# The mixing norm of a block made beside the preceding block's values, feed-forward pieces placed by group of scores, w2 tiles loaded in two parts

## The diff under test

It has four parts.

1. *Norm ahead.* In the value stage the norm of block 0 is made first (W_NORM is now spread over this one only), and the `nb` and the eight `nh` of block b+1 stand between the four `v` units of block b, two `nh` a unit, with two pieces a block (W_V 0.5, put in two halves). The load of a sum may stand 20 units ahead instead of 14, with 3 `accr` buffers instead of 2. The load of wqk is written behind the values of block 0.
2. *Weights.* W_LEAD 6 to 4, W_QK 1 to 0.85, W_S2 0.8 to 0.7, W_FIN 1.5 to 1, the weight of `vt` to a quarter of W_V (0.125 from 0.25). W_S goes from 0.5 to 0.95, but is 0 for the second of each four score groups from the sixth on (t = 5, 9, 13).
3. *w2 in two parts.* Each w2 tile is loaded (and, in the first feed-forward, stored back as bf16) as two DMAs of 11 x 128 columns, each with its own semaphores. The first part of tile n stands behind the last `wa` of tile n-2, the second behind the last `wb`; `wa` waits for the first part alone, `wb` for the second.
4. *Norm weights of q and k.* They are held once each (128 columns of `cf`, which shrinks from 801 to 417 columns) and are repeated over the heads by the access pattern of the two multiplications of `qc`.

The diff, cut to its core (the parts of `wb`, of the stores `Bw2` and of POOL's first loads repeat what `Lw2` shows):

```diff
-GAM, COS, SIN, GQK, LBL, GOUT = 0, 24, 152, 280, 792, 800
-NCF = 801
+GAM, COS, SIN, GQK, LBL, GOUT = 0, 24, 152, 280, 408, 416
+NCF = 417
-W_LEAD, W_NORM, W_V, W_QK, W_S2, W_S, W_P2, W_FIN, W_WO = 6.0, 2.0, 0.25, 1.0, 0.8, 0.5, 0.0, 1.5, 0.85
+W_LEAD, W_NORM, W_V, W_QK, W_S2, W_S, W_P2, W_FIN, W_WO = 4.0, 3.0, 0.5, 0.85, 0.7, 0.95, 0.0, 1.0, 0.85
...
     if seq == 0:
-        m += [(("cw", "wv", seq), 0), (("cw", "wqk", seq, 0), 0)]
+        m.append((("cw", "wv", seq), 0))
+    m += lead(norm(("m", seq, 0)), W_NORM)
     for b in range(4):
-        m += lead(norm(("m", seq, b)), W_NORM)
-        for tt in range(4 * b, 4 * b + 4):
-            m.append((("v", seq, tt), W_V))
+        ahead = norm(("m", seq, b + 1)) if b < 3 else []
+        m += [(y, 0) for y in ahead[0:1]]
+        for i in range(4):
+            m.append((("v", seq, 4 * b + i), W_V * 0.5))
+            m += [(y, 0) for y in ahead[1 + 2 * i:3 + 2 * i]]
+            m.append((("gap",), W_V * 0.5))
+        if b == 0 and seq == 0:
+            m.append((("cw", "wqk", 0, 0), 0))
...
-                    m.append((("S", seq, q, 4 + t), W_S))
+                    m.append((("S", seq, q, 4 + t), 0 if t % 4 == 1 and t > 1 else W_S))
...
-        m.append((("vt", seq, tt), W_V))
+        m.append((("vt", seq, tt), W_V * 0.25))
...
-    for kind, halves, depth in (("w13", ("fa", "fb"), 4), ("w2", ("wa", "wb"), 2)):
+    for kind, halves, depth in (("w13", ("fa", "fb"), 4), ("w2", ("wa",), 2), ("w2", ("wb",), 2)):
...
-            put(last[n - depth] if n >= depth else -1, ("L" + kind, n, x[1], x[2]))
+            part = halves.index(x[0]) if kind == "w13" else int(x[0] == "wb")
+            put(last[n - depth] if n >= depth else -1, ("L" + kind, n, x[1], x[2], part))
...
-        at = max(i - 14, sst[key] + 1, nbs[n - 2][0] if n >= 2 else 0)
+        at = max(i - 20, sst[key] + 1, nbs[n - 3][0] if n >= 3 else 0)
...
-        accr = [sb("accr%d" % i, [128, 512], BF16) for i in range(2)]
+        accr = [sb("accr%d" % i, [128, 512], BF16) for i in range(3)]
...
+        half = lambda a, i: a[:, 11 * i:11 * i + 11, :]
...
-                    w.wait_ge(*at(("w2_%d" if ph else "w2p_%d") % (n % 2), n))
+                    w.wait_ge(*at(("w2_%d%d" if ph else "w2p_%d%d") % (n % 2, int(k == "wb")), n))
...
-                    gq = cf[:, GQK:GQK + 512].rearrange("p (h d) -> p h d", d=64)
+                    q4 = qn[tt % 2].rearrange("p (a h d) -> p a h d", a=2, d=64)
+                    r4 = qr[tt % 3].rearrange("p (a h d) -> p a h d", a=2, d=64)
+                    gq = cf[:, GQK:GQK + 128].rearrange("p (a d) -> p a d", d=64).unsqueeze(2).to_broadcast([128, 2, 4, 64])
...
-                    e.tensor_tensor(out=q3[:, :, 0:16], in0=q3[:, :, 0:16], in1=gq[:, :, 0:16], op=ALU.mult).then_inc(*mark("qg", x[1:]))
-                    e.tensor_tensor(out=r3[:, :, 16:64], in0=q3[:, :, 16:64], in1=gq[:, :, 16:64], op=ALU.mult)
+                    e.tensor_tensor(out=q4[:, :, :, 0:16], in0=q4[:, :, :, 0:16], in1=gq[:, :, :, 0:16], op=ALU.mult).then_inc(*mark("qg", x[1:]))
+                    e.tensor_tensor(out=r4[:, :, :, 16:64], in0=q4[:, :, :, 16:64], in1=gq[:, :, :, 16:64], op=ALU.mult)
...
                 elif k == "Lw2" and x[2] > 0:
-                    _, n, ph, d = x
-                    w.wait_ge(*at("pe", last2[n - 2]))
+                    _, n, ph, d, i = x
+                    w.wait_ge(*at("pe", last2[(n - 2, i)]))
...
-                    e.dma_start(out=w2s[n % 2][:, :, :], in_=w2h_d[ph // 2][d].rearrange("p (c m) -> p c m", m=128)).then_inc(
-                        *mark("w2_%d" % (n % 2), n, 16))
+                    e.dma_start(out=half(w2s[n % 2], i), in_=half(w2h_d[ph // 2][d].rearrange("p (c m) -> p c m", m=128), i)).then_inc(
+                        *mark("w2_%d%d" % (n % 2, i), n, 16))
```

More of the change, by code:

```diff
@@ L254, in schedule @@
             i, x = first[n]
-            put(last[n - depth] if n >= depth else -1, ("L" + kind, n, x[1], x[2]))
+            part = halves.index(x[0]) if kind == "w13" else int(x[0] == "wb")
+            put(last[n - depth] if n >= depth else -1, ("L" + kind, n, x[1], x[2], part))
             if x[1] == 0:
-                put(i + 1, ("B" + kind, n, x[2]))
+                put(i + 1, ("B" + kind, n, x[2], part))
     uses = [(i, x) for i, x in enumerate(u) if x[0] in ("wb", "wo")]
@@ L709, in pe_program @@
                     b = open_bank(x)
-                    w.wait_ge(*at("ls%d" % (nbn[x[1]] % 2), x[1]))
-                    e.matmul(psf[b], lhsT=onesb, rhs=accr[nbn[x[1]] % 2][:, :], start=True, stop=True).then_inc(*full(x))
+                    w.wait_ge(*at("ls%d" % (nbn[x[1]] % 3), x[1]))
+                    e.matmul(psf[b], lhsT=onesb, rhs=accr[nbn[x[1]] % 3][:, :], start=True, stop=True).then_inc(*full(x))
                 elif k == "v":
@@ L1356, in sp_program @@
                 elif k == "Bw2":
-                    _, n, d = x
-                    w.wait_ge(*at("w2p_%d" % (n % 2), n))
-                    e.dma_start(out=w2h_d[0][d].rearrange("p (c m) -> p c m", m=128), in_=w2s[n % 2][:, :, :]).then_inc(*mark("sb2_%d" % (n % 2), n, 16))
+                    _, n, d, i = x
+                    w.wait_ge(*at("w2p_%d%d" % (n % 2, i), n))
+                    e.dma_start(out=half(w2h_d[0][d].rearrange("p (c m) -> p c m", m=128), i), in_=half(w2s[n % 2], i)).then_inc(
+                        *mark("sb2_%d%d" % (n % 2, i), n, 16))
                 elif k == "Lr":
```

31 lines of the change are left out of this document (16 added, 15 removed).

## The computation

```
x = x + 1/2 * SwiGLU_1(rms_norm(x))           # w1, w3: 1024 x 2816, w2: 2816 x 1024
h = rms_norm(x); P = h @ W_in                 # attention q, k, v (8 heads of 64) and HGRN q, f, i, g (4 heads of 128)
A = dilated_attention(rope(norm(q) * q_norm), rope(norm(k) * k_norm), v)   # windows (128,1), (512,4), (2048,16)
R = hgrn2(q, f, i) with a norm and a gate     # chunked linear recurrence, state 128 x 128 per head
x = x + concat(A, R) @ W_out
x = x + 1/2 * SwiGLU_2(rms_norm(x))
```

## The kernel as it stood

| | |
|---|---|
| runs (us) | 3106.32, 3100.69, 3502.55; median 3106.32 |
| profiled execution (us) | 3095.85, its slowest core's span 3094.5 |
| spans of the 8 cores (us) | 3078.7 to 3094.5 |
| busy share of the span | PE 88%, ACT 43%, DVE 40%, POOL 19% |
| granted TensorE clock, mean of core 7 | 0.954 |
| mean over the span, DMA | 141 GB/s |

### Its profile

How to read it: one execution, slowest core, us unless ns; L and a number is a source line. 1 busy time by engine, 2 the same in 40 slices (tenths; PEclk the granted TensorE clock), 3 DMA queues, 4 the chain that set the end, 5 groups by cost and what they waited for, 6 DMA issues and landing times.

```text
span 3094.5 us, 46575 instructions; the slowest of 8 cores (3078.7 to 3094.5 us)
## 1 busy us (share of the span) xinstructions
PE 2734.1 (88%) x14892; PEld 1271.2 (41%) x14892; DVE 1230.7 (40%) x1967; ACT 1330.9 (43%) x2196; POOL 588.8 (19%) x952
## 2 busy tenths in 40 slices
PE   5999998798888898898857889889989898999999
PEld 2444443344434444343323345345444343444444
DVE  3434313254454336453233534442555532544311
ACT  4555422344445356363222444453664531555500
POOL 0000043060060113332210501400332321000000
PEclk9999999899999999998888999999999999999999
DMA  7333499637645735746765245235235377311034
GB/s 190 82 76 72 111 244 270 192 102 183 155 96 157 186 85 138 183 128 173 251 219 166 93 123 162 93 106 169 88 108 167 110 250 234 123 35 42 18 131 133
DMA packets 201517, 436.74 MB, mean 141 GB/s; under 512 B 51168, under 2 KB 76896, under 8 KB 199136
## 3 DMA queue, kind: packets, MB, share of 16 engines
q1 hardware_dynamic: 192992, 380.29, 38.7%
q0 software_dynamic: 8288, 53.48, 11.1%
HBM read 402.24 MB, written 102.24 MB: 163 GB/s over the span
## 4 chain that ended last, share of the span: by engine, by line
PE 65%; DMA 11%; ACT 9%; issue 6%; DVE 4%; SPq 3%; POOL 2%; ACTq 0%; DVEq 0%; POOLq 0%
PE psf L692 22%; PE psf L701 12%; DMA x<-xr 5%; PE pso L692 5%; PE psS L692 5%; ACT fe L853 4%; ACT region L853 4%; PE pso L782 3%; PE pso L701 2%; PE psS L701 2%; PE psS L742 2%; PE psS L782 2%; DMA w2s<-w2ah 2%; PE pso L756 1%; DVE region L1069 1%
## 5 line engine op out<-in xcount | busy, mean ns | idle before, releaser
L692 PE MATMUL psf<-region,w13s 128*128 128x512 bf16 x4232 | 1016.5, 392 | 37.9 <-DVE region L1069 29.0
L692 PEld LDWEIGHTS psf<-region,w13s 128*128 128x128 bf16 x4232 | 413.2, 100 | 542.6 <-issue 105.4
L701 PE MATMUL psf<-region,w2s 128*128 128x512 bf16 x2112 | 497.5, 391 | 54.1 <-DMA w2s<-w2ah 24.1
L853 ACT ACTIVATE fe<-fe 128x512 f32<-128x512 f32 x704 | 443.1, 629 | 66.1 <-ACT fe L853 1.8
L853 ACT ACTIVATE region<-psS 128x1024 bf16<-128x1024 f32 (+3 forms) x267 | 218.1, 817 | 319.8 <-PE psS L742 187.3
L701 PEld LDWEIGHTS psf<-region,w2s 128*128 128x128 bf16 x2112 | 206.0, 100 | 315.4 <-issue 94.2
L853 ACT ACTIVATE fe<-psf 128x512 f32<-128x512 f32 x265 | 157.5, 594 | 364.2 <-PE psf L692 364.0
L1034 DVE TENSOR_TENSOR fu<-psf,fe 128x512 f32<-128x512 f32 x265 | 181.6, 685 | 211.2 <-ACT fe L853 210.6
L1038 DVE TENSOR_TENSOR region<-psf,fu 128x512 bf16<-128x512 f32 x264 | 182.6, 692 | 86.6 <-PE psf L692 61.4
L1194 POOL TENSOR_TENSOR acc<-acc,sq 128x512 f32<-128x512 f32 x96 | 112.8, 1175 | 512.4 <-ACT sq L853 511.7
L1045 DVE SCALAR_TENSOR_TENSOR xr<-psf,xr 128x512 f32<-128x512 f32 x96 | 66.3, 691 | 326.9 <-PE psf L701 290.1
(11 more groups left out here) (128 smaller groups left out, 2736.0 us busy)
## 6 DMA issues: line engine op xcount, KB each, us to landing
w13s<-w13bh SPq DMA_DIRECT2D x110, 512.0 KB, 3.6
xr<-x SPq DMA_DIRECT2D x192, 256.0 KB, 5.2
w13s<-w13ah SPq DMA_DIRECT2D x88, 512.0 KB, 4.6
xh<-x SPq DMA_DIRECT2D x160, 256.0 KB, 5.1
x<-xr SPq DMA_DIRECT2D x128, 256.0 KB, 5.9
w2s<-w2bh SPq DMA_DIRECT2D x40, 704.0 KB, 5.2
w2s<-w2ah SPq DMA_DIRECT2D x32, 704.0 KB, 6.6
region<-vd SPq DMA_DIRECT2D x24, 768.0 KB, 8.8
```

The costliest lines, as they stand in the source:

```text
L692: ins = e.matmul(psf[b], lhsT=w13s[n % 4][:, 0 if k == "fa" else 1, kc, :], rhs=rhs, start=(kc == 0), stop=(kc == 7))
L701: ins = e.matmul(psf[b], lhsT=w2s[n % 2][:, c, :], rhs=rhs, start=(c == 0), stop=(c == NFC - 1))
L853: e.activation(out=out, in_=in_, func=func, **kw).then_inc(*done)
```

## A guess before measuring

TensorE was busy 88% of the span, leaving about 360 us to win; terms summing to -114 us took the profiled 3095.85 us to 2982, set at 2988 us for the median of runs; range 2940 to 3050.

## On the chip

Run time went down by 3.0%.

The changed kernel takes **3010.64 us** (the median of 3008.51, 3010.64 and 3311.63), the kernel before 3106.32. The ratio is **0.9697, 95% interval 0.9656 to 0.9739**: 3% faster, about 96 us where 118 were forecast. Of the four large terms attention and the values of sequence 0 came out near their size, the values of sequence 1 at about half and w2 at half to two thirds; the sum had put at nothing a loss of 29 us of waits (queries and keys) and left out a gain of 16 (recurrence). Some runs of nearly every kernel were disturbed, as the 3311.63 us here, and are left out of all comparisons.

The account below looks back on a forecast made before the run.

Parts of the forecast that it names:

- the four large terms: Values of sequence 1 -30, values of sequence 0 -13, attention -40, w2 tiles -30 us.
- the sum: All predicted terms added: -30 - 13 - 40 - 30 - 2 - 1 + 2 = -114 us.
- the 3044 set for faster: Whole kernel: a time under 3044 us counts as faster, since a measurement tells about 2% from no change.
- Attention, -40: Score groups: steps without a piece fall from 56 to 14 of 152, saving 40 us of waits for ACT.
- nothing is paid back: Attention's pieces come from queries and keys and `vt`, where TensorE has no wait to fill, so no loss there.
- Queries and keys, 0 (-4 to +12): Four stages: three pieces fewer each, TensorE still sets the time, 0 us; ends -4 to +12.
- 59 of 66 us: Queries-and-keys stage: POOL's 50.5 us busy plus 8.7 us late start, against TensorE's 66 us.
- Values of sequence 1, -30: Second value stage: first `v` after 27 us, blocks of 12.4 and 10.4 us; 76.1 instead of 108.6 us, taken as -30.
- Values of sequence 0, -13: First value stage: ends at 595.2 instead of 613.9 us, less three pieces, -13 us; sum wait moves one block on.
- w2, -30: w2 tiles: earlier first parts save 27 of 37.6 us of waits, plus 3 for the clock.
- The threshold of 12 us: Sign in the profile after: waits for w2 tiles under 12 us.
- POOL's pair: Norm-weight multiplications in queries and keys stay at 1.44 us; rival of slower POOL, chance 0.08.

Follow-up runs that it names:

- alone: Kernel before with only the attention placing and weights changed, norms and w2 as before: 0.9964.
- the placing run: Kernel before with attention's pieces placed by group of scores, as many pieces in each stage as before: 0.9893.
- the one behind the transposes: Changed kernel with 18 pieces in each queries-and-keys stage, every piece behind the step's transposes: 0.9633, 2980.59 us.
- untying the norm: Changed kernel with looser `nh` guard, second RS buffer for alternate blocks and values stores one `v` later: 0.9721.
- the run with the sum later: Changed kernel with the next block's `nb` behind the second `v` instead of ahead of the first, in sequence 0: 0.9716.
- The run with this part: Changed kernel with value stage, score groups, `vt` and weights as before; w2 split, third `accr`, earlier sum loads and short norm weights stay: 0.9919.
- The last run: Kernel before with pieces three later in sequence 0, one later in sequence 1, last values store one unit sooner: 3079.70 and 3082.51 us.
- the runs with an early first norm: Changed kernel with sequence 1's first norm made beside the output projection: 0.9734; also with untied norm and 18 pieces behind the transposes: 0.9588.

## Looking back

### Why the prediction was right and where it was wrong

- **Right: the direction and the size within the range.** 3010.6 lies between 2940 and 3050, under the 3044 set for faster. That it is no further off is in part luck: the recurrence, which the sum did not have, made up for half of the loss at queries and keys.
- **Attention, -40: right in its place, wrong in "nothing is paid back".** The score waits fell by 39.7 us in the changed kernel and 41 alone. But the prediction moved pieces out of stages where, it said, PE has no wait to fill.
- **Queries and keys, 0 (-4 to +12): the step that failed.** It asked only whether POOL's total (59 of 66 us) fits, and not in which order ACT finds a piece's silu and a tile's square. Waits rose by 29 us, and the four halves took 10 us more with three pieces fewer in each; the placing run and the one behind the transposes show that neither the number of pieces nor POOL does it but the place of a piece in the step.
- **Values of sequence 1, -30: mis-sized.** The start was right (28.4 us for 27). The cover of a block's norm was priced by its loads alone; the shared RS buffer and the guard, which tie each norm to the block before, were not seen. PE's waits fell by 14 us in the stage, 17 from the moment PE is free for it (core 0), and untying the norm, with the values' stores later, took 10 us more off the stage.
- **Values of sequence 0, -13: about right in size.** Queries and keys begin 15.8 us sooner; less the three pieces (5.2 us) that is 10.6. The second block's sum waits 6.3 us where some 10 were foreseen. The wait for the first sum (17.9), which takes the place of the one for wv, was not; the run with the sum later shows that it costs nothing by itself: wv, and then the tiles, hold PE in its place.
- **w2, -30: mis-sized.** Waits fell by 18.7 us from core 7 to core 0, not 27. The 37.6 us were read on the core that waits longest for w2 (28.8 to 35.6 us on the other seven); in the mean of the cores the waits fall by 13.5 us. The threshold of 12 us for the remaining waits was missed (14.6 to 22.7 by core). The run with this part gives 25 us, near the term, but its waits for sums fall as well, so the nearness does not bear the term out.
- **Not in the sum: the recurrence.** 16 us of waits went there. The last run shows, in the kernel before, that shifting the pieces by three and by one is enough for such a gain; that this is the cause in the changed kernel too is likely and not shown by itself.
- The clock came out above 0.96 (0.963) and POOL's pair kept its time, as written.

### What to carry to other kernels

When filler work is merged into a pipeline by weights, the fraction carried into a stage decides at which point of each step a filler lands; write the order out and choose the point, since the same 18 pieces cost 71 or 82 us. A stage that shows no waits is not free of them: its filler may be what covers them, so price what is taken out by the loop behind it and not by the busiest engine's total. And when work is moved ahead of its time, list every buffer and guard that ties it to the work it now passes.

### What was not expected of the hardware

One wait can stand on another: with the wait of 17.9 us for a sum gone, the weights wv held PE for 10.5 us at nearly the same place. Loads of 352 KB landed in 4.3 us (w2bh, feed-forward 2) and 6.1 (w2ah, feed-forward 1), of 704 KB in 5.2 and 6.6 before, so half the size saved 0.9 and 0.5 us. In the runs with an early first norm the last half of attention with the recurrence took 7 to 10 us more; why stays open.
